# Copying the convolution's inputs out of PSUM on VectorE instead of ScalarE, in an eight-core encoder layer with attention and a gated recurrence

### Which function is being tuned?

```python
u = rms_norm(h, norm_mix[l])
proj = jnp.einsum('bsd,de->bse', u, w_in[l])          # (B, S, 1792)
q, k, v, xl, gl = jnp.split(proj, splits, axis=-1)    # 512 | 128 | 128 | 512 | 512
q = apply_axial_rope(rms_norm(q, q_norm[l]), cos, sin)
k = apply_axial_rope(rms_norm(k, k_norm[l]), cos, sin)
attn_out = block_attention(q, k, v)
xc = centred_depthwise_conv(xl, conv_w[l], conv_b[l])
y_fwd = rg_lru_direction(xc, ..., reverse=False)      # sigmoid gates, then a scan over the tokens
y_bwd = rg_lru_direction(xc, ..., reverse=True)
lru_out = (y_fwd + y_bwd) * jax.nn.gelu(gl)
mixed = concatenate([rms_norm(attn_out, ...), rms_norm(lru_out, ...)])
h = h + mixed @ w_out[l]
u = rms_norm(h, norm_ffn[l])
h = h + (silu(u @ w_gate[l]) * (u @ w_up[l])) @ w_down[l]
```

### Which lines change?

The scheduler gets a new kind of item, `xe`, for positions 6 to 9: an eviction on VectorE. Its signal is counted in a semaphore of its own (`staged_x`), and that of the gates in `staged_g`. The scheduler's constants are set anew, so the order of all engines differs.

```diff
+def evicted(pos):
+
+    return "xe" if 6 <= pos < 10 else "ev"
...
-            add("ev", g, pos)
+            add(evicted(pos), g, pos)
...
+        def staged(g, pos):
+            return (staged_x, 4 * g + pos - 5) if pos < 10 else (staged_g, 4 * g + pos - 9)
...
-                        q.at(act(out=stg[m % 4], in_=src, func=AF.Copy if pos < 10 else AF.Gelu_apprx_tanh)).then_inc(staged, 1)
+                        q.at(act(out=stg[m % 4], in_=src, func=AF.Gelu_apprx_tanh)).then_inc(staged_g, 1)
...
+                elif kind == "xe":
+                    pos = item[2]
+                    m = 8 * g + pos - 6
+                    q.wait_ge(stg_out[m % 4], 16 * (m // 4))
+                    q.wait_ge(proj, 14 * g + PJ_ORDER.index(pos) + 1)
+                    q.at(engine.tensor_copy(out=stg[m % 4], in_=bank(bank_of[("pj",) + item[1:]]))).then_inc(staged_x, 1)
...
-                    q.wait_ge(staged, m + 1)
+                    q.wait_ge(*staged(g, item[2]))
...
-SINGLE = 114
-LAG = 0.2105
+SINGLE = 112
+LAG = 0.2065
...
-CAST_WD = ((), (), (), (), (), (), (('both', 0, 2, 0),), (('tap0', 1, 0, 0),))
+CAST_WD = ((), (), (), (), (), (), (), (('tap0', 1, 0, 0),))
...
-RELEASE_EARLY = -0.4832
-PACE = 3.0213
-C1_AT = ((0, 8), (0, 21), (1, 20), (2, 21))
+RELEASE_EARLY = -0.4031
+PACE = 3.1437
+C1_AT = ((0, 8), (0, 20), (1, 20), (2, 21))
...
-PACE_FROM = 193
+PACE_FROM = 219
...
-CAST_AT = 53.8837
-CAST_STEP = 0.6446
+CAST_AT = 85.9794
+CAST_STEP = -0.2011
 WORTH = 0.15
-XSQ_AT = 6
+XSQ_AT = 7
```

More of the change, by code:

```diff
@@ L95 @@
 KINDS = {
[3 rows of a table removed]
[L99 to L108, removed]
[3 rows of a table added]
@@ new lines @@
+    "ev": ("ACT", 0.6), "qr": ("ACT", 1.35), "exp": ("ACT", 1.02), "tanh": ("ACT", 0.612), "decay": ("ACT", 1.1),
+    "root": ("ACT", 1.1), "mr": ("ACT", 1.35), "hr": ("ACT", 1.35), "hsq": ("ACT", 0.604), "gt": ("ACT", 0.6),
+    "u": ("DVE", 0.72), "qm": ("DVE", 1.428), "rot": ("DVE", 0.72), "o": ("DVE", 1.25), "sums": ("DVE", 0.292),
+    "tap": ("DVE", 1.6), "gx": ("DVE", 1.6), "rx": ("DVE", 1.281), "scan": ("DVE", 2.45), "lro": ("DVE", 1.3),
+    "att": ("DVE", 0.7), "msq": ("DVE", 1.4), "mnm": ("DVE", 0.72), "ra": ("DVE", 0.71), "hadd": ("DVE", 0.7),
@@ new lines @@
+    "u2": ("DVE", 0.596), "gs": ("DVE", 0.611), "ff": ("DVE", 0.72), "hd": ("DVE", 0.732), "st": ("POOL", 0.552),
+    "tap0": ("POOL", 1.95), "cast": ("POOL", 1.4), "square": ("POOL", 2.4), "both": ("POOL", 2.8), "wcast": ("POOL", 0.596),
+    "hs": ("POOL", 0.566), "x": ("SP", 0.084), "rope": ("SP", 0.118), "q": ("SP", 0.1), "os": ("SP", 0.215),
+    "sl": ("SP", 0.1), "rs": ("SP", 0.1), "cl": ("SP", 0.1), "zg": ("SP", 0.109), "lrs": ("SP", 0.1), "rec": ("SP", 0.121),
+    "res": ("SP", 0.223), "attl": ("SP", 0.256),
@@ L109 @@
 }
-RANK = {'xss': -0.08, 'pj': 6.5, 'qy': 1.15, 'qz': 2, 'score': 0.86, 'pv': 2.38, 'gate': 2, 'mss': -0.74, 'hss': 3.5, 'out': 3.99, 'gu': 8, 'dn': 5.43, 'xsq': 4.95, 'xr': 3.0, 'ev': 0.96, 'qr': 0, 'exp': 2, 'tanh': 2, 'decay': 4, 'root': 5.59, 'mr': 3.57, 'hr': 0.63, 'hsq': 2.91, 'gt': 2.55, 'u': 3.83, 'qm': 0.58, 'rot': 1, 'o': 0.94, 'sums': 0.61, 'tap': 5.5, 'gx': 2.5, 'rx': 3, 'scan': 0.5, 'lro': 5.09, 'att': 2.5, 'msq': 1.79, 'mnm': -1.22, 'ra': -1.45, 'hadd': 1, 'u2': 1.09, 'gs': 0.29, 'ff': 0.26, 'hd': -1.03, 'st': 1.6, 'tap0': -0.03, 'cast': 3.97, 'square': -0.42, 'both': 3.12, 'wcast': 5.23, 'hs': 3.15, 'x': -0.36, 'rope': 4.48, 'q': -2.11, 'sl': 0.5, 'os': 2.33, 'rs': 3.31, 'cl': -3.53, 'zg': -0.82, 'lrs': 6.4, 'rec': 4.55, 'res': 0.97, 'attl': -0.19}
+RANK = {'xss': 0, 'pj': 6.5, 'qy': 1.15, 'qz': 2, 'score': 1, 'pv': 2.5, 'gate': 2, 'mss': 0.44, 'hss': 3.59, 'out': 3.99, 'gu': 8, 'dn': 7.13, 'xsq': 4.95, 'xr': 3.5, 'ev': 0.96, 'qr': 0, 'exp': 2, 'tanh': 2, 'decay': 4, 'root': 5.59, 'mr': 0.41, 'hr': 0.63, 'hsq': 1.73, 'gt': 2.64, 'u': 5.11, 'qm': 0.58, 'rot': 1, 'o': 0.94, 'sums': 1.76, 'tap': 5.5, 'gx': 2.5, 'rx': 3.79, 'scan': 0.39, 'lro': 5.09, 'att': 2.36, 'msq': 2, 'mnm': -3.56, 'ra': 0.36, 'hadd': 1.65, 'u2': 2.27, 'gs': 0.08, 'ff': 1.38, 'hd': -0.68, 'st': 1.6, 'tap0': -0.83, 'cast': 6.18, 'square': 0.58, 'both': 2.12, 'wcast': 3.84, 'hs': 6.88, 'x': 1.71, 'rope': 3.38, 'q': 2.27, 'sl': 1.28, 'os': 2.39, 'rs': 0.41, 'cl': -3.66, 'zg': -3.22, 'lrs': 0.38, 'rec': 3.5, 'res': -1.17, 'attl': 4.01, 'xe': 0.76}
@@ L118 @@
 EARLY = 56
-SINGLE = 114
-LAG = 0.2105
+SINGLE = 112
+LAG = 0.2065
 SWITCH = 1.3
 KB_PER_US = 236.1789
-CAST_WD = ((), (), (), (), (), (), (('both', 0, 2, 0),), (('tap0', 1, 0, 0),))
-SHIFT = {('gx', 0): -2.65, ('o', 0): 2.26, ('res', 3): -2.33, ('gt', 7): -1.41, ('hadd', 7): 0.55, ('both', 1): -0.08, ('q', 0): 0.84, ('out', 3): -0.36, ('rec', 3): -0.38, ('dn', 0): 0.32, ('pj', 0): -1.85, ('mnm', 3): -2.41, ('qm', 5): 0.4, ('root', 1): 0.52, ('gu', 5): -1.16, ('attl', 1): 5.78, ('cl', 0): 5.48, ('both', 0): 2.54, ('gt', 5): 0.17, ('mnm', 2): 0.04, ('o', 1): -5.67, ('dn', 6): -4.04, ('x', 5): -3.7, ('square', 1): 1.62, ('hsq', 5): -0.92, ('square', 0): -1.6, ('out', 4): 1.24, ('qm', 4): -0.88, ('att', 0): -5.07, ('msq', 0): 2.19, ('u2', 3): 1.58, ('hadd', 6): 1.24, ('u', 1): 1.86, ('hadd', 3): -5.47, ('tap0', 1): -2.09, ('gt', 2): -0.64, ('msq', 1): -0.86, ('mnm', 6): -1.24, ('res', 2): 1.76, ('x', 0): -2.65, ('msq', 2): -0.56, ('tap0', 0): 4.24, ('exp', 1): -3.3, ('msq', 4): -5.29, ('qm', 6): 0.12, ('rec', 0): -2.39, ('hadd', 5): -4.19, ('os', 1): -0.76, ('x', 2): -1.45, ('score', 1): 0.12, ('mnm', 0): 0.52, ('hadd', 1): -2.07, ('cl', 1): -3.46, ('rx', 1): -0.36, ('dn', 5): -2.11, ('x', 3): -0.92, ('att', 7): -5.49, ('q', 1): 2.73, ('u2', 0): 0.71, ('attl', 7): 1.19, ('attl', 6): -2.05, ('gx', 1): -0.35, ('x', 6): 3.2, ('res', 0): -0.89, ('attl', 3): -2.22, ('dn', 2): 1.11}
@@ new lines @@
+CAST_WD = ((), (), (), (), (), (), (), (('tap0', 1, 0, 0),))
+SHIFT = {('gx', 0): -5.62, ('o', 0): 2.4, ('res', 3): -2.33, ('hadd', 7): 0.55, ('out', 3): -0.36, ('rec', 3): -0.38, ('pj', 0): -1.85, ('mnm', 3): 1.88, ('qm', 5): 0.4, ('root', 1): 0.52, ('gu', 5): -1.16, ('attl', 1): 4.09, ('both', 0): 3.6, ('gt', 5): 0.17, ('mnm', 2): 0.04, ('o', 1): -7.36, ('dn', 6): -4.04, ('x', 5): -3.7, ('square', 1): 0.18, ('hsq', 5): -0.92, ('out', 4): 1.24, ('os', 0): -2.07, ('qm', 4): -0.88, ('att', 0): -5.07, ('msq', 0): 2.19, ('hadd', 6): 1.24, ('u', 1): 0.64, ('hadd', 3): -6.45, ('gt', 2): -3.3, ('msq', 1): -0.86, ('mnm', 6): -1.24, ('res', 2): 1.76, ('x', 0): -2.66, ('msq', 2): -0.56, ('tap0', 0): 4.24, ('exp', 1): -3.3, ('qm', 6): 0.12, ('rec', 0): -2.39, ('hadd', 5): -4.19, ('os', 1): -1.71, ('x', 2): -1.45, ('xsq', 0): -3.34, ('score', 1): 0.12, ('rx', 1): -0.36, ('dn', 5): -1.01, ('x', 3): -0.92, ('att', 7): -7.88, ('hsq', 3): 1.53, ('hsq', 7): 3.71, ('root', 0): -3.33, ('pj', 1): -3.77, ('u2', 1): -0.52, ('zg', 0): 1.54, ('gt', 3): -3.11, ('msq', 3): 0.3, ('res', 1): -1.71, ('gu', 1): -0.63, ('hsq', 4): -0.48, ('attl', 3): -2.33, ('xsq', 1): -1.31, ('pj', 2): -0.1, ('u2', 6): -2.26, ('qr', 0): 1.54, ('hsq', 0): 0.79, ('qm', 1): -1.71, ('out', 7): -3.67, ('msq', 7): 4.2, ('score', 0): 0.01, ('u', 0): -1.34, ('ev', 7): 0.11, ('qm', 0): -0.62, ('out', 2): 0.19, ('gate', 0): 0.15, ('attl', 6): 0.75, ('gx', 1): -1.58, ('zg', 1): 0.02}
@@ L271, in after @@
         return [("rot", g, pos)]
-    if kind == "ev":
+    if kind in ("ev", "xe"):
         m = 8 * g + item[2] - 6
@@ L275, in after @@
     if kind == "st":
-        return [("ev",) + item[1:]]
+        return [(evicted(item[2]),) + item[1:]]
     if kind == "q":
@@ L548, in order_all @@
     return [("consts",)] + [x for _, x in sorted(order, key=lambda e: e[0])]
-W_IN_AT = 19.0286
-W_IN_STEP = 1.4517
-LATER = {('out', 'wcast'): 14.98, ('gu', 'wcast'): 8.37, ('dn', 'wcast'): 8.18, ('sums', 'sl'): 6.62, ('sl', 'os'): 4.0, ('rs', 'sums'): 0, ('attl', 'rs'): 1.88, ('att', 'attl'): 2.0, ('lro', 'zg'): 2.21, ('lro', 'lrs'): 6.08, ('tap0', 'cl'): 3.28, ('square', 'lrs'): 2.99, ('o', 'os'): 1.84}
+W_IN_AT = 17.9886
+W_IN_STEP = 1.847
+LATER = {('out', 'wcast'): 12.31, ('gu', 'wcast'): 8.55, ('dn', 'wcast'): 3.19, ('sums', 'sl'): 6.74, ('sl', 'os'): 3.29, ('rs', 'sums'): 0, ('attl', 'rs'): 3.03, ('att', 'attl'): 1.31, ('lro', 'zg'): 2.21, ('lro', 'lrs'): 3.96, ('tap0', 'cl'): 3.28, ('square', 'lrs'): 1.8, ('o', 'os'): 1.39}
 CAST_ROOM = 7.8605
-CAST_AT = 53.8837
-CAST_STEP = 0.6446
+CAST_AT = 85.9794
+CAST_STEP = -0.2011
 WORTH = 0.15
-XSQ_AT = 6
+XSQ_AT = 7
 SPARE = {'pj': 0, 'xss': 2, 'gate': 0}
@@ L563 @@
 TAIL = 0.02
-FEAR = 0.284
+FEAR = 0.2673
 class Slots:
@@ L599, in freed_by @@
     if kind == "pj":
-        return ("qm" if item[2] in QK else "ev",) + item[1:]
+        return ("qm" if item[2] in QK else evicted(item[2]),) + item[1:]
     if kind == "gate":
@@ L624, in frees @@
         return [item]
-    return [item] if kind == "ev" and item[2] not in QK else []
+    return [item] if kind == "xe" or kind == "ev" and item[2] not in QK else []
 def place(plan):
@@ L868, in build @@
```

(4 more changed lines are left out.)

### Where does the old version spend its time?

One profiled execution on the slowest core, in us unless ns is written; L12 is line 12 of the kernel. 1 busy time (PEld: TensorE's weight loads), 2 busy tenths in 40 slices (PEclk: granted clock), 3 DMA queues, 4 the chain that ended last, 5 costly groups with the idle time before them and its releaser, 6 DMA issues.

```text
span 1866.9 us, 38171 instructions; the slowest of 8 cores (1843.6 to 1866.9 us)
## 1 busy us (share of the span) xinstructions
PE 1706.5 (91%) x15314; PEld 706.0 (38%) x15314; DVE 959.0 (51%) x1237; ACT 1091.7 (58%) x1368; POOL 270.7 (15%) x295
## 2 busy tenths in 40 slices
PE   5999877856798989889999899999999999999998
PEld 2444322311233333333333334444444444444443
DVE  2555565765637476362263632576754565444231
ACT  3777997999677987987779767463221131131110
POOL 2223334452001112110011100130000000000000
PEclk9999978878899999999999999999999999999999
DMA  9786797998655455463443653577896675755622
GB/s 183 207 224 197 158 163 139 153 153 168 179 150 125 130 138 179 141 180 108 127 136 117 170 153 104 163 216 224 238 297 184 191 237 154 224 168 166 185 75 84
DMA packets 168809, 312.19 MB, mean 167 GB/s; under 512 B 32704, under 2 KB 45248, under 8 KB 168640
## 3 DMA queue, kind: packets, MB, share of 16 engines
q1 hardware_dynamic: 130832, 248.22, 47.3%
q0 software_dynamic: 37808, 61.54, 15.8%
HBM read 282.64 MB, written 70.12 MB: 189 GB/s over the span
## 4 chain that ended last, share of the span: by engine, by line
PE 69%; ACT 11%; DMA 10%; issue 4%; DVE 4%; SPq 1%; POOL 0%; POOLq 0%; DVEq 0%; ACTq 0%
PE ps_all L991 33%; PE ps_all L993 16%; PE ps_all L1022 7%; PE ps_all L1050 5%; ACT arena L1171 5%; PE ps_all L1066 4%; DMA arena<-gl_d 2%; DMA arena<-xT 2%; DMA arena<-rs_d 2%; PE ps_all L1072 2%; DMA lr_d<-arena 1%; ACT arena L1183 1%; DMA gl_d<-arena 1%; ACT L1171 1%; ACT L1195 1%
## 5 line engine op out<-in xcount | busy, mean ns | idle before, releaser
L991 PE MATMUL ps_all<-arena 128*128 128x512 bf16 x3050 | 661.1, 379 | 1.4 <-ACT arena L1124 0.7
L1171 ACT ACTIVATE arena<-ps_all 128x1024 bf16<-128x1024 f32 x512 | 499.1, 1030 | 98.9 <-PE ps_all L1050 97.1
L991 PEld LDWEIGHTS ps_all<-arena 128*128 128x128 bf16 x3050 | 298.0, 98 | 361.3 <-issue 2.7
L993 PE MATMUL ps_all<-arena 128*32 128x512 bf16 x6744 | 401.0, 384 | 12.4 <-DVE arena L1382 9.3
L1223 ACT ACTIVATE arena<-ps_all 128x512 f32<-128x512 f32 x176 | 105.4, 599 | 402.0 <-PE ps_all L991 346.8
L993 PEld LDWEIGHTS ps_all<-arena 128*32 128x32 bf16 x6744 | 181.9, 98 | 202.1 <-issue 29.3
L1382 DVE SCALAR_TENSOR_TENSOR arena<-arena,ps_all 128x512 f32<-128x512 f32 x176 | 120.5, 685 | 253.2 <-ACT arena L1223 253.0
L1050 PE MATMUL ps_all<-arena 64*128 64x512 bf16 x1024 | 172.8, 399 | 81.6 <-ACT arena L1171 80.6
L1022 PE MATMUL ps_all<-arena 128*128 128x512 bf16 x832 | 204.9, 394 | 10.9 <-DVE arena L1271 4.6
L1389 DVE SCALAR_TENSOR_TENSOR arena<-arena,ps_all 128x512 bf16<-128x512 f32 x176 | 120.7, 687 | 113.4 <-PE ps_all L993 76.8
L1066 PE MATMUL ps_all<-arena 128*32 128x512 bf16 x2048 | 165.6, 402 | 7.3 <-DVE arena L1279 6.7
(11 more groups left out here) (73 smaller groups left out, 1349.9 us busy)
## 6 DMA issues: line engine op xcount, KB each, us to landing
arena<-wg_s SPq DMA_DIRECT2D x176, 256.0 KB, 2.8
arena<-wu_s SPq DMA_DIRECT2D x176, 256.0 KB, 2.7
arena<-wd_s SPq DMA_DIRECT2D x128, 352.0 KB, 3.6
arena<-xT SPq DMA_DIRECT2D x64, 512.0 KB, 8.4
arena<-wo_s SPq DMA_DIRECT2D x64, 256.0 KB, 3.9
outT<-arena POOLq DMA_DIRECT2D x64, 256.0 KB, 3.3
xl_d<-arena POOLq DMA_DIRECT2D x32, 256.0 KB, 5.4
gl_d<-arena POOLq DMA_DIRECT2D x32, 256.0 KB, 7.8
```

The source lines that it names most:

```text
L991: return mm(out, lhsT=w, rhs=rhs, start=start, stop=stop)
L993: ins = mm(out[32 * f:32 * f + 32, :], lhsT=w[:, 32 * f:32 * f + 32], rhs=rhs, start=start, stop=stop)
L1171: q.at(act(out=Pb[i % NPB], in_=bank(pair(i)[0], 1024), func=AF.Exp, scale=0.125)).then_inc(exped, 1)
```

### How fast was the old version?

| | before |
|---|---|
| time, median of 3 (lowest to highest) | 1873.54 us (1871.81 to 2069.76) |
| the profiled execution: its time | 1868.69 us |
| the profiled execution: span of the slowest core | 1866.9 us |
| spans of the 8 cores | 1843.6 to 1866.9 us |
| granted TensorE clock, mean of a core | 0.964 to 0.971 |
| TensorE busy | 1706.5 us (91%) |
| ScalarE busy | 1091.7 us (58%) |
| VectorE busy | 959.0 us (51%) |
| GpSimd busy | 270.7 us (15%) |

### Faster or slower?

Change in run time: +0.58%.

The changed kernel takes 1881.46 us (median of 8 runs, 1877.95 to 1886.13) against 1872.67 us: 1.0058 of the kernel before, 95% interval 1.0039 to 1.0078. That is a small loss, 9 to 11 us, and clear of noise. A second set of runs of the same kernel on another occasion gave 1.0058 again (1.0041 to 1.0074).

The account below looks back on a forecast made before the run. ScalarE was taken to set the pace from 187 to 467 us (253.8 of 280 us busy). 1873.5 - 7.2 (copies off ScalarE) + 2 (held banks) - 2 (rest of the order) gave about 1866 us, range 1850 to 1882.

Parts of the forecast that it names:

- The rest of the new order gains 2 us: Later feed-forward pace, 112 instead of 114 single scores, other ranks: on stretches where TensorE is nearly full, 2 us gain.
- 7.2 us off ScalarE are 7.2 us off the time: From 187 to 467 us, 12 convolution-input copies at 596 ns leave ScalarE, which sets the pace: 7.2 us gain.
- VectorE has room, and held-up banks cost 2 us: VectorE, busy 172.7 of 280 us, takes 8.2 us more; copies behind 2.5 us scans hold PSUM banks, costing 2 us.
- My strongest way to the other side: Projection banks freed late by VectorE starve TensorE and lower its clock: about 1 us per 24 tiles beyond the saving, 1891 us.
- The change removes no table loads, and the new order shifts their number by a few: Gelu evictions carry 5 table loads of 1283 ns, 6.4 us; copies need none, and reordering shifts the number either way.

### Why was the prediction wrong?

I had forecast 1866 us, a gain of 7 us, by moving the copies off ScalarE where it is busiest. The time was 1881.46 us, a loss (ratio 1.0058, 1.0039 to 1.0078). That it still lies just inside the range of 1850 to 1882 us is owed to the width of the range, not to the mechanism. Two terms of the sum failed: the new order was put down as 2 us of gain and cost 12.8 us when set alone (1878.3 against 1865.5 us), and the move was put down as 7.2 us of gain less 2 and gave nothing (1865.7 against 1865.5 us).

**The main cause, which the prediction did not have.** Before TensorE can project a chunk of 512 tokens, the chunk's inputs are normalised: ScalarE squares them, TensorE sums the squares, ScalarE takes a reciprocal root, VectorE scales eight tiles with it. The new order puts the third chunk's reciprocal root behind the second chunk's four GeLUs and the table load back from them, and the last square that it needs between the second and the third of them. On one core TensorE then has nothing to project for 4.2 us (4.2 to 4.6 on each of the eight; no such gap before the change), gets its first eight operands one every 0.66 us (5.0 us to the next tile instead of 1.7), and does 32 small matmuls in 3.5 us instead of 1.95, at a granted clock of 0.66 over 15 us. That is 4.2 + 3.3 + 1.5 = 9.0 us on that core. In the mean of all cores the step from the second chunk's 32 small matmuls (its value projection) to the third's grew by 8.0 us, from 29.5 to 37.5. Putting only that root, the eight scaled tiles and the four loads behind them late in the kernel before made it 1.0061 of itself (1.0046 to 1.0076), as slow as the whole change (1.0058). Moving the root early in the changed kernel, with the squares, sums and scaled tiles that belong to it, closed this gap (one of 1.4 us, made by the move itself, stood in its place) and brought back half of the span that the new order costs (7.2 of 14.7 us in the mean of the cores). Giving it back all of its old order ahead of attention left 1.0016 (0.9994 to 1.0037).

**"The rest of the new order gains 2 us."** This is the step that failed first and most. The argument was that the new order falls on stretches in which TensorE is nearly full, 136.6 us busy of 140, so that it could matter little. The runs show the other side of it: what was lost where TensorE was full was not made up later (12.4 us at the first attention score, 13.0 at the last exponential), and the term was a loss of 12.8 us. The larger part is made ahead of attention: the changed kernel took 1882.1 us, and 1872.6 us with the old order put back there and nowhere else. The diff named the suspect: the squares of the next chunk were tied to a later projected tile than before (`XSQ_AT` 6 to 7, which are the fourth and the sixth tile in the order of projection). Computed on the host and not timed, the old constants with `XSQ_AT = 7` alone put the third chunk's root behind three of the four GeLUs, and the new ones with `XSQ_AT = 6` behind two of them. So this constant does much of it, and not all.

**"7.2 us off ScalarE are 7.2 us off the time."** Wrong too. With the copies moved and nothing else, the kernel took 1.0007 of its time (0.9992 to 1.0022). From 187 to 467 us ScalarE of one core shed 6.8 us of work, with 97 exponentials in both cases, and its wait for score matmuls ahead of them went from 4.5 to 8.8 us, with 2.1 us more ahead of a table load. TensorE, at a granted clock of 0.84 in that stretch, was close behind ScalarE, and my reading, which no run here tests, is that the copies had been filling time in which ScalarE would otherwise have waited for it. The Trainium skill, "Perfetto Trace Analysis", section "Identifying the Most-Contended Engine", takes the engine of the highest occupancy (TensorE is judged by other figures there) as the one to optimize first. By this measurement relieving ScalarE, at 91% busy, bought nothing.

**"VectorE has room, and held-up banks cost 2 us."** The room was there: 12 copies at 684 ns as forecast. A cost of the hold-up did not show in the time, as the move alone was not slower beyond 0.2%. My strongest way to the other side, banks freed late by VectorE for 1891 us (its terms add up to 1890), had the right direction and was not what made the loss. It is seen on one of the eight cores of the changed kernel: there a copy held VectorE for 7.7 us until a staging buffer's store had landed, TensorE stood idle for 2.6 us more, and the step between the two chunks' values took 41.4 us where the other seven took 36.8 to 37.4.

**"The change removes no table loads, and the new order shifts their number by a few."** Right: from 187 to 467 us one core has 32 before and 32 with the move alone; in the mean of the eight cores the kernel before has 30.6 and the changed one 27.6. But the loads mattered by their place, not by their number. A load is 1283 ns in this trace, and what stands behind a switch to GeLU waits for both loads and for four GeLUs that come as fast as TensorE projects: from 84.97 to 92.77 us. The Trainium skill, "ScalarE: Activation LUTs", section "What ACT_TABLE_LOAD costs", gives 1283 ns for the load, which agrees, and about 1380 ns of drain beside it. No such drain is seen here: the work ahead of the load ends at 84.95 and the GeLU starts at 86.27 after a load from 84.97 (1.30 us in all), and the measurement decides.

**What stays open.** The second chunk's values were 3.0 us late in the profiled execution of the changed kernel. Kernels with the new order ahead of attention had them at 62.1 to 64.1 us and kernels with the old one at 61.1 to 62.5, so a good part of the 3.0 us is not the order's. Behind the first score the new order seems to keep 3 to 5 us of the mean span. A trace of it may be this: in the kernels with the new order, some cores' ScalarE waits for a staged convolution input's store ahead of the last chunk's GeLUs, near 400 us. With the old order restored ahead of attention four cores wait 7 to 17 us there, and take 1021 to 1028 us from the first to the last exponential; the other four do not wait and take 1010 to 1019. In the kernel before no core waits over 1.6 us (1007 to 1025 us). Of these eight cores those that wait also start attention later, by 3.5 us in the mean, and no run here isolated the wait.

### What carries over to other kernels?

Moving work off the busiest engine and setting a new order are two changes: build each alone, and do it by freezing the order and relabelling the engine, which costs a few lines. Where the engine that sets the pace is full, look in the new order at each border between tiles of work for the one small chain that feeds the next tile (sum, reciprocal root, scale), and ask what it now stands behind, above all a switch of ScalarE's tables. And before counting a saving on an engine at 91%, read what the work next to it would wait for once it is gone.

### What did the runs show of the hardware that was not expected?

A gap of 4.2 us on TensorE cost 8 to 9 us, as the eight matmuls after it were paced by their operands, and the 32 after those ran at a low clock (2.7 to 3.6 us on the eight cores in place of 1.95). A loss of 12.4 us at the first score was 13.0 us some 1,000 us later: all through attention, where TensorE's granted clock and ScalarE's waits might have taken it up, the distance from first score to last exponential stayed at 1025 to 1034 us in all eight profiles, as the mean of their cores. And work taken off an engine that was busy for 91% of a stretch came back as waiting: 98 exponentials in 280 us before and after, with 4.8 us of wait ahead of them and then 10.4.
